# Second norm of a hybrid decoder layer taken by halves of the tokens beside the last down product, with the down loads in another order

**Profile.** One profiled execution on the slowest core, in us unless ns is written; L12 is line 12 of the kernel. 1 busy time (PEld: TensorE's weight loads), 2 busy tenths in 40 slices (PEclk: granted clock), 3 DMA queues, 4 the chain that ended last, 5 costly groups with the idle time before them and its releaser, 6 DMA issues. The chain is left out here.

```text
span 1107.9 us, 12455 instructions; the slowest of 8 cores (1097.5 to 1107.9 us)
## 1 busy us (share of the span) xinstructions
PE 1033.3 (93%) x4706; PEld 852.1 (77%) x4706; DVE 744.6 (67%) x910; ACT 508.9 (46%) x661; POOL 41.3 (4%) x26
## 2 busy tenths in 40 slices
PE   6939899999999999999899999959989999999997
PEld 6827788888888888887678887748868778877775
DVE  1666776667666766754455467367997566799886
ACT  3424444444344434441112233235675556778775
POOL 0000000000000000000000002130030000200000
PEclk9969999999999999999999999979999999999999
DMA  9002643554354344598995964422314335799995
GB/s 273 7 20 76 205 156 114 171 171 150 98 190 170 118 149 152 169 314 270 332 323 187 285 210 151 170 96 76 114 57 133 127 102 189 233 336 326 328 332 192
DMA packets 56532, 201.51 MB, mean 182 GB/s; under 512 B 6424, under 2 KB 6936, under 8 KB 56216
## 3 DMA queue, kind: packets, MB, share of 16 engines
q1 hardware_dynamic: 56472, 200.71, 54.7%
HBM read 159.79 MB, written 40.89 MB: 181 GB/s over the span
## 5 line engine op out<-in xcount | busy, mean ns | idle before, releaser
L1118 PE MATMUL ps<-b_op,w_hi 128*128 128x512 f32 x1232 | 386.3, 395 | 22.7 <-DVE gu L877 17.6
L1118 PEld LDWEIGHTS ps<-b_op,w_hi 128*128 128x128 f32 x1232 | 235.0, 191 | 73.4 <-issue 21.6
L1118 PE MATMUL ps<-b_op,w_lo 128*128 128x512 f32 x616 | 242.9, 394 | 0.0
L1386 PE MATMUL ps<-hid_in,w_hi 128*128 128x512 f32 x616 | 192.5, 394 | 9.3 <-DMA hid_in<-hidden_d 6.8
L1386 PEld LDWEIGHTS ps<-hid_in,w_hi 128*128 128x128 f32 x616 | 116.6, 190 | 35.9 <-issue 11.6
L1118 PEld LDWEIGHTS ps<-b_op,w_lo 128*128 128x128 f32 x616 | 117.6, 191 | 25.0
L1386 PE MATMUL ps<-hid_in,w_lo 128*128 128x512 f32 x308 | 121.0, 393 | 0.0
L809 DVE TENSOR_TENSOR w_lo<-w_raw,w_hi 128x1024 fp32r<-128x1024 f32 (+1 forms) x54 | 67.0, 1240 | 68.5 <-ACT w_hi L802 68.4
L802 ACT CAST w_hi<-w_raw 128x1024 fp32r<-128x1024 f32 (+1 forms) x54 | 54.9, 1017 | 126.3 <-PE ps L1118 94.5
L1386 PEld LDWEIGHTS ps<-hid_in,w_lo 128*128 128x128 f32 x308 | 58.7, 190 | 12.4
L597 DVE TENSOR_TENSOR w_lo<-w_raw,w_hi 128x1024 fp32r<-128x1024 f32 x43 | 57.7, 1347 | 14.3 <-ACT w_hi L585 13.6
(11 more groups left out here) (453 smaller groups left out, 1720.7 us busy)
## 6 DMA issues: line engine op xcount, KB each, us to landing
hidden_d<-store SPq DMA_DIRECT2D x77, 512.0 KB, 4.7
hid_in<-hidden_d SPq DMA_DIRECT2D x77, 512.0 KB, 5.3
w_raw<-w_stream SPq DMA_DIRECT2D x64, 512.0 KB, 5.9
w_raw_last<-w_stream SPq DMA_DIRECT2D x38, 512.0 KB, 17.8
w_raw_late<-w_stream SPq DMA_DIRECT2D x28, 512.0 KB, 17.8
w_raw<-up_stream SPq DMA_DIRECT2D x27, 512.0 KB, 4.6
up_raw<-up_stream SPq DMA_DIRECT2D x17, 512.0 KB, 4.3
xs<-x_t SPq DMA_DIRECT2D x8, 512.0 KB, 10.9
```

The source lines that it names most:

```text
L1118: mm = nc.tensor.matmul(out_t[:, g * HALF:(g + 1) * HALF], wt[n % SLOTS][:, w], b_op[j][:, hl, k, :], start=(opens and k == 0 and i == 0), ...
L1386: mm = nc.tensor.matmul(down_out(i, m), wt[n % SLOTS][:, w], h[:, hl, :], start=(p == 0 and a == 0), stop=(p == PAIRS - 1 and a == 2), ski ...
```

**Starting point.**

- time, median of 3 runs: 1107.24 us (1107.21 to 1108.91)
- time of the profiled execution: 1109.73 us
- its span, slowest core (core 3): 1107.9 us
- spans of the 8 cores: 1097.5 to 1107.9 us
- TensorE busy: 1033.3 us, 93%
- VectorE, ScalarE, GpSimd busy: 744.6, 508.9, 41.3 us
- mean granted TensorE clock, core 3: 0.977
- DMA: 201.51 MB, 182 GB/s over the span

**Computes.**

```python
x = x + 0.5 * swiglu(rms_norm(x, ffn1_norm), w_gate, w_up, w_down)      # first feed-forward block, D_FF = 2816
z = rms_norm(x, mix_norm) @ w_in                                        # the second norm; keys, queries, gates ...
```

**Change tried.** Five things are edited together.

1. The norm is taken in 12 steps, `NORM_STEPS`: tiles 4 to 7 with all tokens and tiles 0 to 3 with the late tokens during product 6 (group 0 one step, groups 1 to 3 two each, group 4 one), then tiles 0 to 3 with the early tokens after product 6.
2. The gates and the first keys are multiplied for the late tokens first (all channels), then for the early tokens; U_KM is split before the early steps.
3. VectorE adds the squares (`dve_square_sum`) and GpSimd no longer does. The sums over channels are taken by 8 matmuls of `sqacc` with a column of ones in place of 8 transposes and a reduction; root and 1/rms are taken ahead of the gates' copies.
4. Loads: raw_b groups 0 to 3 are issued at unit first + 2 of the last up pair and 4, 5 at first + 6 (before: 0, 1 at first + 4, the others from first + 6 to v = 2); x is loaded again in four quarters of 1 MB at v = 5, 8, 10, 20 (before: two halves of 2 MB at v = 3, 7), where v counts groups of the down product; the hidden load of the tile stored last is issued two loads later. Two hidden buffers and two of raw_c change places.
5. VectorE adds the result of product 0 in groups 2 to 5 of product 1, not 0 to 3.

```diff
+NORM_STEPS = ([(KH, ALL_TOKENS)] + [step for d in range(KH - 1) for step in ((KH + 1 + d, ALL_TOKENS), (d, LATE))]
+              + [(KH - 1, LATE)] + [(d, EARLY) for d in range(KH)])
...
-        raw_c = tiles_at("raw_c", *lo_at[4:8], m_base, m_base + 2 * tile_bytes)
+        raw_c = tiles_at("raw_c", *lo_at[4:8], lo_at[2], lo_at[3])
...
+        def pe_square_sums(pe):
+            pe.wait_ge(s_acc, len(NORM_STEPS))
             for j in range(KT):
-                mm = nc.tensor.transpose(ps[2][:, j * P:(j + 1) * P], sqacc[:, j * P:(j + 1) * P], ident[:])
+                mm = nc.tensor.matmul(ps[2][:, j:j + 1], sqacc[:, j * P:(j + 1) * P], ones[:], start=True, stop=True,
+                                      skip_group_check=True)
...
+        def act_norm(act, j):
+            d, t = NORM_STEPS[j]
+            act.wait_ge(s_xadd, added(d, t))
             g = C_GAIN + KT + d
+            nc.scalar.activation(ra_hi[:, d, t], x[:, d, t], ACT.Copy, scale=col[:, g:g + 1]).then_inc(s_ahi, 1)
             if j == 0:
                 nc.scalar.activation(sqacc[:], x[:, d, :], ACT.Square).then_inc(s_acc, 1)
             else:
+                before = [i for i in range(1, j) if (NORM_STEPS[i][1] is ALL_TOKENS) == (t is ALL_TOKENS)]
+                if before:
+                    act.wait_ge(s_acc, before[-1] + 1)
+                nc.scalar.activation(squares_at(j), x[:, d, t], ACT.Square).then_inc(s_sq, 1)
...
+        def dve_square_sum(dve, j):
+            t = NORM_STEPS[j][1]
+            dve.wait_ge(s_sq, KT + j)
+            dve.wait_ge(s_acc, j)
+            nc.vector.tensor_tensor(sqacc[:, t], sqacc[:, t], squares_at(j), ALU.add).then_inc(s_acc, 1)
...
-                if DOWN_ORDER[i] == 3 and u < KH:
-                    act_norm(act, KH + u)
-            split_hi(act, U_GATES)
-            for d in range(KH):
-                act_norm(act, d)
+                if i == LAST_ADDED and u < KH:
+                    if u == 0:
+                        act_norm(act, 0)
+                    else:
+                        act_norm(act, 2 * u - 1)
+                        act_norm(act, 2 * u)
+                if i == LAST_ADDED and u == KH:
+                    act_norm(act, 2 * KH - 1)
+                    split_hi(act, U_GATES)
             split_hi(act, U_KM)
+            for j in range(2 * KH, len(NORM_STEPS)):
+                act_norm(act, j)
...
-                if i > 0 and u < KH:
+                if i == 1 and u >= 2:
+                    dve_adds(dve, 0, u - 2)
+                if i > 1 and u < KH:
                     dve_adds(dve, i - 1, u)
...
+            split_lo(dve, U_KM)
             for d in range(KH):
                 dve_adds(dve, LAST_ADDED, d)
                 if d > 0:
-                    dve_norm_tile(dve, d - 1)
-            dve_norm_tile(dve, KH - 1)
-            split_lo(dve, U_KM)
+                    dve_norm_pair(dve, 2 * KH + d - 1)
+            dve_norm_pair(dve, len(NORM_STEPS) - 1)
...
-            residual_at = {3: 1, 7: 0}
+            residual_at = {5: 2, 8: 3, 10: 1, 20: 0}
+            late = hidden_index(0, PAIRS - 1)
...
                 while nxt < end:
-                    sp_hidden(sp, nxt)
+                    if nxt != late:
+                        sp_hidden(sp, nxt)
+                    if nxt == late + 2:
+                        sp_hidden(sp, late)
                     nxt += 1
...
-            gates(D_ORDER[:KH])
+            gates(D_ORDER, LATE)
             ready(pe, U_KM)
-            products(pe, U_KM, halves(ps[1]), ks=D_ORDER[:KH])
-            gates(D_ORDER[KH:])
-            products(pe, U_KM, halves(ps[1]), ks=D_ORDER[KH:KH + 1])
-            pe_turn_squares(pe)
-            products(pe, U_KM, halves(ps[1]), ks=D_ORDER[KH + 1:KH + 3])
+            keys(D_ORDER, late)
+            gates(D_ORDER[:KH], EARLY)
+            keys(D_ORDER[:KH], early)
+            pe_square_sums(pe)
+            gates(D_ORDER[KH:], EARLY).then_inc(s_unit, 1)
+            keys(D_ORDER[KH:KH + 2], early)
             pe_spread(pe)
```

More of the change, by code:

```diff
@@ L722, in dve_stats @@
         def dve_stats(dve):
[L723 to L726, removed]
             dve.wait_ge(s_root, 3)
-            dve_rsqrt(dve, rstd_c[:], rstd_c[:], ssv[:], root[:], ssum[:], 1.0 / D, s_nr,
+            dve_rsqrt(dve, rstd_c[:], rstd_c[:], ssv[:], root[:], ps[2][:, 0:KT], 1.0 / D, s_nr,
                       norm_steps).then_inc(s_rc, 1)
[L731 to L734, removed]
-                nc.gpsimd.tensor_tensor(sqacc[:], sqacc[:], sq[(j - 1) % 2][:], ALU.add).then_inc(s_acc, 1)
         sums_per_pair = 4
@@ L1507, in sp_down_loads @@
             if n == first + 1:
[L1508 to L1509 removed]
+                for u in range(4):
+                    sp_down_raw(sp, 0, u)
             if n == first + 2:
[L1511 to L1512 removed]
+                for u in range(4):
+                    sp_down_raw(sp, 1, u)
             if n == first + 3:
@@ L1568, in pe_project, with gates, keys @@
         def pe_project(pe):
-            def gates(ks):
+            def gates(ks, t):
+                o = ps[0][:, t]
                 for k in ks:
-                    pe.wait_ge(s_alo, D_ORDER.index(k) + 1)
+                    pe.wait_ge(s_alo, normed(k, t))
                     for i, a in enumerate((ra_hi, ra_lo)):
-                        for o, t in halves(ps[0]):
-                            mm = nc.tensor.matmul(o, w_hi[slot(U_GATES)][:, k * P:(k + 1) * P], a[:, k, t],
-                                                  start=(k == D_ORDER[0] and i == 0),
-                                                  stop=(k == D_ORDER[-1] and i == 1))
-                if ks[-1] == D_ORDER[-1]:
-                    mm.then_inc(s_unit, 1)
+                        mm = nc.tensor.matmul(o, w_hi[slot(U_GATES)][:, k * P:(k + 1) * P], a[:, k, t],
+                                              start=(k == D_ORDER[0] and i == 0),
+                                              stop=(k == D_ORDER[-1] and i == 1))
+                return mm
+            late, early = [(ps[1][:, t], t) for t in (LATE, EARLY)]
+            def keys(ks, target):
+                return products(pe, U_KM, [target], ks=ks, last=False)
             ready(pe, U_GATES)
             pe.wait_ge(s_xadd, XADDS[DOWN_ORDER.index(3)])
-            gates(D_ORDER[:KH])
+            gates(D_ORDER, LATE)
             ready(pe, U_KM)
-            products(pe, U_KM, halves(ps[1]), ks=D_ORDER[:KH])
-            gates(D_ORDER[KH:])
-            products(pe, U_KM, halves(ps[1]), ks=D_ORDER[KH:KH + 1])
-            pe_turn_squares(pe)
-            products(pe, U_KM, halves(ps[1]), ks=D_ORDER[KH + 1:KH + 3])
+            keys(D_ORDER, late)
[4 more added lines that the diff above has]
+            keys(D_ORDER[KH:KH + 2], early)
             pe_spread(pe)
@@ L1593, in pe_project @@
             mm.then_inc(b["x_turned"], 1)
-            products(pe, U_KM, halves(ps[1]), ks=D_ORDER[KH + 3:])
+            keys(D_ORDER[KH + 2:], early).then_inc(s_unit, 1)
             for c in range(MH):
```

116 lines of the change are left out of this document (55 added, 61 removed).

**Outcome.** New time over old: 0.9776, so faster.

**1083.19 us**, median of 4 runs (1080.32 to 1085.07), against 1107.22 us (1105.78 to 1108.91): ratio 0.9776, 95% interval 0.9755 to 0.9797. That is 24.0 us less by the medians; 28.8 had been forecast. The profiled execution went from 1109.73 to 1082.75 us, 27.0 less. In some executions of any kernel, and in all on the chip of runs 9 to 12, the cores of one die show a lower granted clock and take some per cent longer; such executions are in the medians given but in no ratio.

What follows compares the result with a forecast made beforehand. TensorE was busy 93% of the span, so only its pauses and lower-clock stretches could be won. Loads 8.8, product 6 4.1 and down end to queries 15.9 sum to 28.8 us: 1107.24 to 1078.4 us, range 1074 to 1087.

Steps and rivals of the forecast that it cites:

- Norm out of product 5: Change from product 5 to 6: the 2.5 us wait and 1.6 us of lower clock go, 4.1 us won.
- VectorE's group: Product 6: VectorE's largest group takes 5.8 us against TensorE's 5.45; three overrun by 0.35 us each, covered by the lead.
- Down end to queries: Last down product to first query matmul: 21.7 us in place of 37.6, a gain of 15.9 us.
- The ones matmuls: Sums of squares after product 6: eight one-column matmuls at 0.213 us each, 1.7 us; lower bound 0.9 us.
- GpSimd's fills: Beside VectorE's early norm steps: two fills add about 1.1 us, 10.6 us in all, still under TensorE's 13.6 us.
- Adds of product 0 later: End of product 1: product 2 waits for its PSUM behind the last add, 0.4 us lost (0 to 0.8).
- The loads: Products 0 to 2: 9.7 us of excess less 0.5 for load 10 and 0.4 for adds, 8.8 us won (7.4 to 9.7).
- Rest: Stages behind the first query matmul, 356 us: unchanged, so the gain is passed on whole.
- the loads stay late: Rival, products 0 to 2: half to all of the 9.7 us comes back, 1083 to 1088 us; chance 0.10.
- VectorE never became the bound: Rival, behind product 6: half steps and handovers cost double, TensorE waits 3 to 4 us, 1082 to 1084 us; chance 0.07.
- nothing swallowed the gain later: Rival, after 751 us: a path that does not start earlier takes back 10 to 20 us, 1088 to 1098; chance 0.06.
- the clock rose: Rival, whole kernel: the clock falls as TensorE's pauses go; 70 us at half speed gives 1113 us; chance 0.03.

Runs made afterwards that it cites:

- Run 9: Kernel before with one edit: VectorE adds the squares as whole tiles, GpSimd none; mean span 1100.4 us on cores 0 to 3, kernel before 1106.6.
- Run 12: Changed kernel, hidden loads 8 and 9 behind last stores, x by channel tiles (v = 5, 6, 10, 12), product 0 added a group sooner; mean span 1077.8 us.
- Run 10: Changed kernel with the squares added by GpSimd again, in the 12 steps; mean span 1080.8 us on cores 0 to 3.
- Run 8: Kernel before with one edit: U_KM split ahead of the late norm steps; 1103.58 us, ratio 0.9908.
- run 1: The changed kernel measured again with no edit; 1085.56 us, ratio 0.9768 to the kernel before.
- Run 4: Changed kernel with four of raw_b's six tiles issued behind hidden load 10, not ahead of the last stores; 1087.79 us, ratio 0.9804.
- Runs 11: Changed kernel with hidden loads 8 and 9 behind the last stores and x by channel tiles at v = 5, 6, 10, 12; mean span 1079.0 us.
- run 2: Changed kernel with hidden load 10 issued in its own turn again, ahead of loads 11 and 12; 1086.66 us, ratio 0.9783.

**Why the prediction was right, and where it missed.**

Forecast 1078.4 us, measured 1083.2: inside the range and faster. The mechanisms named behind the last product and at product 6 came as forecast; the gain by the loads did not. Step by step, with the profiled execution's own sum (span 1079.1 forecast, 1080.9 measured):

- **Norm out of product 5: right.** 4.1 us forecast, 4.35 measured (excess of products 5 and 6, 2.65 + 1.70, gone on every core). Run 9 adds to the cause: without GpSimd's adds the same 4.35 us go with the norm left where it was. Run 10 has the adds on GpSimd and the norm in product 6, and the 4.35 us are gone too. So either half of the change is enough by itself, and what cost was the two together. In the kernel before three weight splits in product 5 fell beside GpSimd's adds; the last was ready at 682.29, and TensorE went on at 682.39, from a wait for which the view names no releaser (core 3; 1.22 us is what a split takes alone):

```profile
679.73 2.56 DVE L809 TENSOR_TENSOR w_lo<-raw_d,w_hi 128x1024 fp32r<-128x1024 f32 x1 [1.91 <-ACT w_hi L802]
...
682.39 1.11 PE L1386 MATMUL ps<-hid_in,w_hi 128*128 128x512 f32 x2 [2.49 <-issue]
```

  In run 9, core 0, the same split is done 1.9 us ahead of product 6's first matmul.
- **VectorE's group: right.** 5.8 us forecast for the largest group. The rows of one, core 5:

```profile
683.39 1.23 DVE L817 TENSOR_TENSOR w_lo<-raw_d,w_hi 128x1024 fp32r<-128x1024 f32 x1 [2.42 <-ACT w_hi L810]
684.54 0.68 DVE L1406 SCALAR_TENSOR_TENSOR x<-ps,x 128x512 f32<-128x512 f32 x1
685.14 1.28 DVE L702 SCALAR_TENSOR_TENSOR ra<-x,col,ra 128x1024 fp32r<-128x1024 f32 x1
686.33 1.22 DVE L709 TENSOR_TENSOR sqacc<-sqacc,sq_all 128x1024 f32<-128x1024 f32 x1
687.47 0.75 DVE L702 SCALAR_TENSOR_TENSOR ra<-x,col,ra 128x512 fp32r<-128x512 f32 x1
688.13 0.69 DVE L709 TENSOR_TENSOR sqacc<-sqacc,sq_half 128x512 f32<-128x512 f32 x1
...
705.15 1.23 DVE L602 TENSOR_TENSOR w_lo<-w_raw,w_hi 128x1024 fp32r<-128x1024 f32 x1 [3.77 <-ACT w_hi L590]
...
713.99 0.69 DVE L709 TENSOR_TENSOR sqacc<-sqacc,sq_half 128x512 f32<-128x512 f32 x1
```

  They sum to 5.85 us. But each begins before the one ahead has ended by its record, and the next group's split starts at 688.84, 5.45 us behind this one's: the group takes what TensorE's 24 matmuls take, and the overrun of 0.35 us a group did not come. The half steps take 0.75 and 0.69. U_KM's low half is done at 706.4, 0.1 us ahead of the end at 706.5 (0.5 forecast), and is wanted 16 matmuls later.
- **Down end to queries: right.** 21.7 us forecast, 21.8 on all 8 cores. The squares are summed at 714.7, 8.2 us after the end of product 6 (9.5 forecast), and asked for at 720.1. Run 8 gives the order of U_KM's split 8.5 of the 16 us when done alone, run 9 the squares 2.5. What is left, some 5 us, falls to the halves and the sums by ones together; no run takes these apart.
- **The ones matmuls: the right 1.7 us by a wrong reading.** I took the 16 instructions of the earlier trace rows for sixteen calls at 0.213 us and charged eight. They are eight calls of two instructions each, which ran there at 0.213 an instruction. Here the eight calls are again 16 instructions, at 0.107. Nor was 0.213 the price at full pace, as "at full clock" had it: in the kernel before four transposes took 0.22 us each just ahead of them and the 512-column matmuls at 41 us 0.43, where later ones take 0.12 and 0.227, although the records show clock 1.00 at both places. Twice the count and half the price cancelled: luck. The Trainium skill (TensorE: Matmul & The Clock Gate, Back-to-back issue gap) has about 81 ns for a matmul of 128 columns in a stream; by it sixteen are an estimated 1.3 us, against 1.71 measured, so the rule is nearer to the trace than I had held against it.
- **GpSimd's fills: harmless, as costed or better.** They fall beside VectorE's early steps, which take no longer for it (0.69 an add; 0.75 the low half at 708.22, beside the end of the second fill):

```profile
707.65 0.95 POOL L2277 MEMSET r_d<- 4x1024 f32 x1
```

- **Adds of product 0 later: right.** 0.4 us forecast, a wait of 0.3 us on every core and an excess of 0.49 in product 1. Run 12, with the adds a group sooner, has neither.
- **The loads: the step that failed.** 8.8 us forecast (7.4 to 9.7). Products 0 to 2 went from 8.7 to 2.9 us on the median core, 5.8 us. Two terms of it were mis-sized. First, the 9.7 us of excess was core 3's, which I took for all; the median core had 8.7. Second, load 10: "I allow 0.5 us (0 to 1.5)", and it cost 2.3 us (3.2 in run 1; 1.0 to 6.3 over the cores of both), with 3.6 us of wait and the lower clock behind it on the slowest core. The step behind that was that the last store "now lands 1 to 2 us earlier". It landed later: 23.9 us behind the first down matmul, where it was 22.4 (medians over cores), and load 10 at 29.2, where it was 26.8 and TensorE wants it at 27.2. I had counted what is issued from 495 on and taken the `raw_b` bytes as gone from there. But they went into a stretch in which the DMA engines were full in the kernel before already: from 465 to 485 its 8 cores had a share of 0.96 to 1.01. So what was moved ahead pushed the rest back. The share is 0.96 from 489.6 to 521 where it was 0.83, and SyncE waits 5.8 and 6.1 us at down loads for earlier ones to land, which it did on no core before. A smaller slip: `raw_b` tiles issued behind 487 were 1.8 MB and are 0.8, so 1.0 MB moved and not 1.5. Run 4, with bytes put off, shows the other side: the store earlier by 2 us, product 1 slower by 4. Runs 11 and 12 take these us back with no byte less.
- **Rest: right.** 353.5 and 353.0 us behind the first query matmul on the median cores: the gain was passed on whole.

Of the rivals, "the loads stay late" came in part: 3.0 of the 8.8 us are missing, where its smaller case had 4.9; VectorE never became the bound, nothing swallowed the gain later, and the clock rose (mean 0.977 to 0.984 on the slowest cores) and did not fall.

That the forecast of the profiled span came within 1.8 us is partly luck. It was worked out on core 3, and between the slowest cores, 3 before and 5 after, the loads won only 9.7 - 7.3 = 2.4 us (8.8 forecast), while 3.6 us came off behind the first query matmul (356.2 to 352.6) and 0.8 ahead of the down part, in stages that the forecast left as they were and that differ as much between the cores of one execution.

The terms measured on median cores give 4.35 + 16.0 + 5.8 = 26.2 us, in agreement with the spans (1102.5 to 1076.4, 26.1); the slowest cores of the profiled executions give 27.0 and the runs' medians 24.0. The profiled execution before was 2.5 us above its median and that after 0.4 below, which is the difference between the last two. I had passed the gain from one execution to the median unchanged; why single executions differ by so much stays open, though an excess of product 0 that differs by 5 us between cores is part of what the slowest core draws from.

**What to carry to other kernels.**

Where two engines slow each other, price an added instruction by its row without the other beside it: VectorE alone did a low half and a square sum in 2.5 us, and the low half by itself beside GpSimd's adds in 3.0. Work moved out of a crowded stretch of a DMA queue helps only if the place it goes to has free share; look at the share of both places, and at every core's excess, before you count bytes as gone. When a queue in order stands for a late store, ask what is issued ahead of the store before you reorder what stands behind it: run 2's reordering gave nothing, and the store landed 12.5 us behind its issue in the changed kernel and 8.7 in run 12. When several edits go in together, try each alone in the kernel before and take it alone out of the changed one: only runs 9 and 10 together show that the gain at product 6 could be had in two ways.

**What the runs showed of the hardware.**

- A VectorE operation with two SBUF inputs takes 1.2 to 1.3 us on a whole tile alone and 2.6 to 3.4 beside GpSimd's `tensor_tensor` (half tile: 0.74 and 1.19 to 1.28); the adds, with one input from PSUM, keep their 0.68. The Trainium skill (SBUF — State Buffer, SBUF: two separate sides) describes an exclusive lock of the port pair shared by the two: who starts first has it for the whole instruction, and the other is blocked. The trace of the kernel before agrees, core 3:

```profile
726.37 3.14 POOL L735 TENSOR_TENSOR sqacc<-sqacc,sq 128x1024 f32<-128x1024 f32 x1
...
730.35 0.94 POOL L2246 MEMSET r_d<- 4x1024 f32 x1
```

```profile
723.95 3.37 DVE L690 SCALAR_TENSOR_TENSOR ra<-x,col,ra 128x1024 fp32r<-128x1024 f32 x1
727.24 3.36 DVE L597 TENSOR_TENSOR w_lo<-w_raw,w_hi 128x1024 fp32r<-128x1024 f32 x1
730.52 2.35 DVE L597 TENSOR_TENSOR w_lo_mid<-w_raw,w_hi_mid 128x1024 fp32r<-128x1024 f32 x2
```

  The GpSimd add ends at 729.51 and the split that began beside it 1.09 us later, at 730.60: most of its 1.22 us came behind the add. The low half ahead of it ends at 727.32, and the add, which begins at 726.37 and takes 2.4 us alone, ends 2.2 us behind that. So each stands until the other has ended, and a VectorE operation is longer by about what is left of GpSimd's when it starts. The fill at 730.35, a `memset`, which reads nothing, makes none longer: two splits, the first beside it, take 2.35 us.
- One-column matmuls of float32 are two instructions a call, 0.107 us each here. In the first norm the same form ran at 0.213, and transposes and 512-column matmuls near it at half their later pace too, though the records show clock 1.00 there; why stays open.
- Under load, from 489.6 to 557 in the changed kernel, a 2 KB packet took 110 to 118 ns and one of 4 KB 190 to 197 ns (means of its 8 cores), so the smaller costs 12 to 24% more by the byte. With reads and stores mixed the engines gave 301 to 346 GB/s at a share of 0.99 to 1.00, by the stretch taken.
- A store behind full DMA engines took 10.7 to 13.8 us from its issue to its landing in the changed kernel, and 8.1 to 9.1 in run 12. Behind TensorE's wait of 3.6 us a pair of matmuls took 1.19 us in place of 0.61.
